# Last gate of a decoder layer: contiguous K chunks and column halves, a row scale behind the next tile's split, scatter indices copied ahead of the wait

## The chip, the core and the metric

The kernel runs on one NeuronCore of a Trainium2 chip. The metric is the device time in microseconds (us). The profile is one execution taken by the hardware profiler; "TensorE", "VectorE", "ScalarE", "GpSimd" and "SyncE" are PE, DVE, ACT, POOL and SP in its rows, and a Q behind a name (SPq) means the instruction queue of that engine.

## The reference

One layer of a hybrid decoder on x of 512 rows by 1024 columns, all in float32. Only the last part is touched by the gate edit, and only the store of the expert rows by the scatter edit:

```python
h = h + concatenate([y_a, y_b]) @ w_out              # two mixers, 512 + 512 columns
hn = rms_norm(h, g_ffn)
h = h + hier_moe(hn, ...)                            # 32 experts, each row goes to two of them
gate = sigmoid(rms_norm(h, g_ple) @ w_ple_gate)      # w_ple_gate: 1024 x 1024
h = h + (p @ w_ple) * gate                           # p @ w_ple was computed ahead
```

`rms_norm` is `h * rsqrt(mean(h*h) + eps) * g`. The gain `g_ple` varies along K and is multiplied into the weights; the row factor is applied behind the product, as the scale of the sigmoid.

## The kernel before

The 512 rows are four tiles of 128 rows (`NT = 4`, index t), 1024 columns are eight K chunks of 128 (`KD = 8`, index k). The residual `h` stays in SBUF as 128 partitions x 4 tiles x 1024. The engines run in their own program order and meet only at semaphores, so the order of calls in each engine's block is the schedule.

**Experts.** Rounds process one pair of experts with up to 32 rows each; there are 28 rounds in this run. ScalarE evicts a round's result into one half of `ya` (L1108) and adds to `ya_ready_moe`. On GpSimd, `scatter` (L537) waits for that semaphore, copies the round's column of the index table `sidx` into `scol`, waits for the copy, and starts an indirect DMA (L543) of the rows into `y_rows` in DRAM. `gather` does the like for the input rows of a later round (L527), and the two alternate. When the last rounds' scatters have landed, SyncE loads the rows back: `yg[0]`, then the second half of the gate's weights (`load_wpg(1)`, L454), then `yg[1]`, `yg[2]`, `yg[3]` (L462), 1 MB each, the weights 2 MB for each half of 512 columns. The first half of the weights is loaded earlier, behind the expert weights.

**The last gate.** Float32 accuracy comes from three products of fp32r parts: upper times upper, lower weights times upper rows, upper weights times lower rows.

- ScalarE `upper_gate(half)` (L1125) makes the upper part of the gain-scaled weights, eight instructions for each half of 512 columns; VectorE `lower_gate(n)` (L1475) makes the lower part, n = 0 to 7 for the first half, 8 to 15 for the second.
- VectorE `combine(t)` (L1458) adds the two weighted expert rows to `h[:, t]`, two instructions over 1024 columns.
- TensorE `transposes_of_result(t)` (L894) turns the tile by eight transposes into two PSUM banks. The chunk k is made of the columns 8p + k, to match weights that lie with eight successive K rows on one partition.
- ScalarE `upper_result(t)` (L1132) and VectorE `lower_result(t)` (L1481) split the turned tile into `hp_hi` and `hp_lo`, one instruction for each bank.
- TensorE runs 24 matmuls for each tile and half, n = 2t + half, into bank n % 4 (L922 to L924), and turns tile t + 1 between the two halves of tile t. Ahead of the first tile it runs 12 and 10 transposes of the identity (L906, L909).
- ScalarE `squares(2, t)` (L936) sums the squares; VectorE `row_scale(t)` turns them into the row factor by 12 instructions on one column, each waiting for the one before (L1160 to L1166). ScalarE `sigmoids(t)` (L1119) waits for it (`rsp_ready`), and VectorE `finish(t)` multiplies and adds (L1467, L1469). SyncE then stores the tile, the last one in two halves.

VectorE's order is `lower_gate(0..7)`, `combine(0)`, and then for each t:

```python
lower_result(t)
if t + 1 < NT: combine(t + 1)
if t == 0: lower_gate(8..15)
row_scale(t)
if t: finish(t - 1)
```

ScalarE's is `upper_gate(0)`, and for each t `upper_result(t)`, `upper_gate(1)` if t is 0, `squares(2, t)`, `sigmoids(t - 1)`.

Of the kernel before, what the change touches and what calls it, by code (L numbers as in the profile page):

```python
# [21 lines left out]
ALU = mybir.AluOpType  # L22
# [3 lines left out]
P = 128  # L26
S = 512
D = 1024
NT = S // P
KD = D // P  # L30
# [20 lines left out]
def hybrid_layer(nc, x, p, g_mix, w_in, g_v_a, w_s, b_s, g_q, g_k, g_out_a, g_out_b, w_out, g_ffn,  # L51
# [4 lines left out]
    win_v = w_in[0].rearrange("(p k) n -> p k n", k=KD)  # L56
    wout_v = w_out[0].rearrange("(k p) n -> p k n", p=P)
    wple_v = w_ple[0].rearrange("(k p) n -> p k n", p=P)
    wpg_v = w_ple_gate[0].rearrange("(p k) n -> p (k n)", k=KD)
    gate_v = w_gate_e[0].rearrange("e (p k) f -> e p (k f)", k=KD)  # L60
    up_v = w_up_e[0].rearrange("e (p k) f -> e p (k f)", k=KD)
    down_v = w_down_e[0].rearrange("e (c p) d -> e p c d", p=P)
# [8 lines left out]
    with ctx:  # L71
# [9 lines left out]
        def sem(name):  # L81
            return ctx.enter_context(nc.semaphore(name))


        h = sb("h", [P, NT, D])
# [28 lines left out]
        wpg, wpg_lo = tiles(wpg_raw), tiles(fp22("wpg_lo", 12288, 8192))  # L114
        wpg_hi = [tiles(fp22(f"wpg_hi{b}", 20480 + 4096 * b, 4096)) for b in range(2)]
        hp_hi = hi4[:, 0:2048].rearrange("p (b k t) -> p b k t", b=2, k=KD)
        hp_lo = fp22("hp_lo", 24576 + 4096, 2048)[:, :].rearrange("p (b k t) -> p b k t", b=2, k=KD)
# [208 lines left out]
        block_done = sem("block_done")  # L326
        ya_ready_moe = sem("ya_ready_moe")
        y_free = sem("y_free")
        xg_landed = sem("xg_landed")
        xgc_ready = sem("xgc_ready")  # L330
        h2_ready = sem("h2_ready")
# [20 lines left out]
        def _(sp):  # L352
# [34 lines left out]
            for t in range(1, NT):  # L387
# [9 lines left out]
                     (goab[:, 0:4], g_out_a[0].rearrange("(k p) -> p k", p=P)),  # L397
                     (goab[:, 4:8], g_out_b[0].rearrange("(k p) -> p k", p=P)),
                     (g3[:, 1], g_ffn[0].rearrange("(p k) -> p k", k=KD)),
                     (g3[:, 2], g_ple[0].rearrange("(p k) -> p k", k=KD)),  # L400
                     (wr[:, :, 0:NG], w_group[0].rearrange("(p k) n -> p k n", k=KD)),
                     (wr[:, :, NG:], w_expert[0].rearrange("(p k) n -> p k n", k=KD))]
            assert len(small) == N_SMALL
# [45 lines left out]
            refill(0, NPAIR - 4, E - 2)  # L449
            end = sp.value_load(regs[0:1, 3 * NPAIR - 3:3 * NPAIR - 2], min_val=1, max_val=NR)  # L450
            sp.wait_ge(block_done, end)
            wpg_kn = wpg_v.rearrange("p (k n) -> p k n", k=KD)
            def load_wpg(b):
                sp.dma_start(wpg[:, :, 512 * b:512 * b + 512], wpg_kn[:, :, 512 * b:512 * b + 512])\  # L454
                    .then_inc(ld_wpg[b], 16)

            load_wpg(0)
# [18 lines left out]
        def _(pool):  # L476
# [59 lines left out]

            def scatter(r, b):  # L537

                pool.wait_ge(ya_ready_moe, r + 2)
                pool.tensor_copy(scol[:, b:b + 1], sidx[:, bass.ds(r, 1)]).then_inc(column_ready, 1)  # L540
                pool.wait_ge(column_ready, 1)
                pool.sem_clear(column_ready)
                pool.indirect_dma_start(out=y_half, out_offset=bass.IndirectOffsetOnAxis(ap=scol[:, b:b + 1], axis=0),  # L543
                                        in_=ya[:, 512 * b:512 * b + 512], in_offset=None,
                                        bounds_check=2 * PAIRS - 1, oob_is_err=False).then_inc(st_y[b], 16)
# [21 lines left out]
        def _(pe):  # L567
# [325 lines left out]

            def transposes_of_result(t):  # L894

                pe.wait_ge(h2_ready, 2 * t + 2)
                if t:
                    pe.wait_ge(hplo_ready, t)
                rows = h[:, t].rearrange("p (a k) -> p k a", k=KD)
                for j in range(KD):  # L900
                    last = nc.tensor.transpose(ps[4 + j // 4][:, j % 4 * P:j % 4 * P + P], rows[:, j], ident[:, :])  # L901
                last.then_inc(rt_done, 1)

            pe.wait_ge(ld_yg[0], 16)
            for _ in range(12):
# [4 lines left out]
            for t in range(NT):  # L910
                for half in range(2):
                    n = 2 * t + half
                    if half == 0:
                        pe.wait_ge(hplo_ready, t + 1)
                    if n >= 4:
                        pe.wait_ge(sg_ready, n - 3)
                    for k in range(KD):
                        if t == 0:
                            pe.wait_ge(pglo_ready, KD * half + k + 1)
                        c = slice(half * 512, half * 512 + 512)  # L920
                        upper, lower = wpg_hi[half][:, k], wpg_lo[:, k, c]
                        mm(ps[n % 4][:, :], hp_hi[:, t % 2, k], upper, start=(k == 0), stop=False)  # L922
                        mm(ps[n % 4][:, :], hp_hi[:, t % 2, k], lower, start=False, stop=False)  # L923
                        last = mm(ps[n % 4][:, :], hp_lo[:, t % 2, k], upper, start=False, stop=(k == KD - 1))  # L924
                    last.then_inc(pg_done, 1)
                    if half == 0 and t + 1 < NT:
                        transposes_of_result(t + 1)
# [3 lines left out]
        def _(act_e):  # L931
# [193 lines left out]
                    e_.activation(wpg_hi[half][:, k], wpg[:, k, c], ACT.Copy, scale=g3[:, 2, k:k + 1]).then_inc(pghi_ready, 1)  # L1125

            def upper_result(t):
                act_e.wait_ge(rt_done, t + 1)
                if t >= 2:
                    act_e.wait_ge(pg_done, 2 * (t - 1))  # L1130
                for b in range(2):
                    e_.activation(hp_hi[:, t % 2, 4 * b:4 * b + 4], ps[4 + b][:, :].rearrange("p (k t) -> p k t", k=4),  # L1132
                                  ACT.Copy).then_inc(hphi_ready, 1)

# [13 lines left out]
        def _(dve):  # L1148
# [305 lines left out]

            def combine(t):
                dve.wait_ge(ld_yg[t], 16)
                for k in range(2):
                    v.scalar_tensor_tensor(out=h[:, t], in0=yg[t][:, k], scalar=cw[:, k, t:t + 1], in1=h[:, t],  # L1458
                                           op0=ALU.mult, op1=ALU.add).then_inc(h2_ready, 1)
                    dve.wait_ge(h2_ready, 2 * t + k + 1)  # L1460

            def finish(t):
                for half in range(2):
                    n = 2 * t + half
                    dve.wait_ge(sg_ready, n + 1)
                    c = slice(half * 512, half * 512 + 512)
                    v.tensor_tensor(pW[:, t, c], pW[:, t, c], sg[:, n % 2], ALU.mult).then_inc(sg_used, 1)  # L1467
                    dve.wait_ge(sg_used, n + 1)
                    v.tensor_tensor(h[:, t, c], h[:, t, c], pW[:, t, c], ALU.add).then_inc(out_ready, 1)  # L1469
# [8 lines left out]
            def lower_result(t):  # L1478
                for b in range(2):
                    dve.wait_ge(hphi_ready, 2 * t + b + 1)  # L1480
                    ins = v.tensor_tensor(hp_lo[:, t % 2, 4 * b:4 * b + 4],  # L1481
                                          ps[4 + b][:, :].rearrange("p (k t) -> p k t", k=4),
                                          hp_hi[:, t % 2, 4 * b:4 * b + 4], ALU.subtract)
                ins.then_inc(hplo_ready, 1)

            def row_scale(t):
                dve.wait_ge(sq_done[2], t + 1)
                rsqrt(rs[:, 2, t:t + 1], ss3[:, 2, t:t + 1], D, 1)
                dve.sem_inc(rsp_ready, 1)
# [4 lines left out]
            for t in range(NT):  # L1494
                lower_result(t)
                if t + 1 < NT:
                    combine(t + 1)
                if t == 0:
                    for n in range(KD, 2 * KD):
                        lower_gate(n)  # L1500
                row_scale(t)
                if t:
                    finish(t - 1)
            finish(NT - 1)


# [20 lines left out]
```

## Time and profile before

| | |
|---|---|
| time of three runs, median | 588.94 us (588.57 to 591.16) |
| the profiled execution's own time | 586.44 us |
| its span in the trace | 584.7 us (1.7 us of its time lie around the span) |
| TensorE busy | 492.8 us, 84% |
| VectorE busy | 241.8 us, 41% |
| ScalarE busy | 191.4 us, 33% |
| GpSimd busy | 76.9 us, 13% |
| DMA | 141.02 MB, mean 241 GB/s |

The times of the stages lie in the trace from the span's start: the experts end at about 515 us, the gate takes the rest. A busy share is a mean over stages with different limits, so the stage from 513 us to the end has to be read by itself. Matmul ends are modelled, so the start of a matmul is the surer time.

### The profile page before, as it was taken

What the parts mean: (1) busy time and instruction counts of PE and PEld (TensorE: products, weight loads), DVE (VectorE), ACT (ScalarE), POOL (GpSimd) and SP (SyncE); (2) the same over time, 40 slices, a digit from 0 to 9 for tenths busy, and PEclk for the clock granted to TensorE, in tenths of its full rate; (3) what the DMA queues carried; (4) which work ended last, traced back from release to release, by engine and by line L of the source; (5) the groups of instructions that cost most, each with busy time, mean ns of one, the idle gap of its engine ahead of it and who ended that gap; (6) DMA issues with size and microseconds to landing.
All of it is one profiled execution on the core that took longest, in us unless ns stands there. A gap on an engine that the chain in (4) does not pass through costs nothing. (4 is left out here: it accounts for less than half of the span.)

```text
span 584.7 us, 10509 instructions
## 1 busy us (share of the span) xinstructions
PE 492.8 (84%) x3941; PEld 331.1 (57%) x3942; DVE 241.8 (41%) x585; ACT 191.4 (33%) x378; POOL 76.9 (13%) x136
## 2 busy tenths in 40 slices
PE   6999999999876989987688889889876548838896
PEld 6888877777535868853244445445432224417685
DVE  4389562579564255466111111111110001155972
ACT  5464348869773211113111111111110001156220
POOL 2000000000000000001133333333331103310000
PEclk9999999999987889989799999999997779969999
DMA  8530312030440340069999999999999999957001
GB/s 327 152 135 10 144 35 111 22 123 2 183 177 0 127 162 36 37 283 410 356 408 423 424 424 424 371 416 410 361 421 425 427 423 424 389 207 296 36 37 72
DMA packets 39656, 141.02 MB, mean 241 GB/s; under 512 B 8880, under 2 KB 9904, under 8 KB 31440
## 3 DMA queue, kind: packets, MB, share of 16 engines
q1 hardware_dynamic: 34544, 131.77, 56.4%
q0 software_dynamic: 4800, 8.41, 3.8%
q10 hardware_dynamic: 288, 0.53, 0.2%
q8 instruction: 15, 0.25, 0.2%
q14 instruction: 9, 0.07, 0.0%
HBM read 136.48 MB, written 11.53 MB: 253 GB/s over the span
## 5 line engine op out<-in xcount | busy, mean ns | idle before, releaser
L861 PE MATMUL ps<-mem 128*32 128x256 f32 x1792 | 110.4, 401 | 27.9 <-DMA mem<-in_w_up_e 21.6
L861 PEld LDWEIGHTS ps<-mem 128*32 128x32 f32 x1792 | 65.1, 116 | 82.0 <-issue 33.4
L1449 DVE TENSOR_TENSOR mem<-mem,ps 128x128 f32<-128x128 f32 x28 | 8.1, 288 | 192.8 <-ACT mem L1103 192.8
L875 PE MATMUL ps<-mem 128*32 128x512 f32 x448 | 53.9, 596 | 12.8 <-ACT mem L1105 11.9
L596 PE MATMUL ps<-hi,hi 128*128 128x512 f32 x160 | 64.3, 402 | 0.0
L596 PE MATMUL ps<-hi,lo 128*128 128x512 f32 x160 | 62.6, 391 | 0.0
L596 PE MATMUL ps<-lo,hi 128*128 128x512 f32 x160 | 62.3, 390 | 0.0
L1103 ACT ACTIVATE mem<-ps 128x128 f32<-128x128 f32 x28 | 7.8, 278 | 119.6 <-PE ps L861 119.6
L1108 ACT ACTIVATE mem<-ps 128x512 f32 x28 | 16.7, 597 | 63.3 <-PE ps L875 63.3
L516 POOL DMA_INDIRECT mem<-hn_rows,gidx x4 | 4.2, 1046 | 240.5 <-DMA hn_rows<-mem 233.0
L596 PEld LDWEIGHTS ps<-hi,hi 128*128 128x128 f32 x160 | 30.1, 188 | 6.7 <-DVE lo L1181 1.1
L596 PEld LDWEIGHTS ps<-hi,lo 128*128 128x128 f32 x160 | 30.0, 188 | 6.5
L596 PEld LDWEIGHTS ps<-lo,hi 128*128 128x128 f32 x160 | 30.1, 188 | 5.7
L1190 DVE SCALAR_TENSOR_TENSOR lo<-raw,g,hi 128x512 fp32r<-128x512 f32 x40 | 27.1, 746 | 13.3 <-ACT hi L949 13.1
L516 POOL DMA_INDIRECT mem<-hn_rows,gcol x28 | 29.4, 1051 | 24.0 <-POOL gcol L532 24.0
L875 PEld LDWEIGHTS ps<-mem 128*32 128x32 f32 x448 | 13.9, 108 | 32.8 <-issue 31.5
L543 POOL DMA_INDIRECT y_rows<-mem,scol x28 | 28.9, 1031 | 24.4 <-POOL scol L540 15.7
L922 PE MATMUL ps<-wpg_hi,hi 128*128 128x512 f32 x64 | 25.4, 397 | 3.4 <-DVE hp_lo L1481 3.4
L974 ACT ACTIVATE mem<-ps,rs 128x512 f32<-128x512 f32 x20 | 13.7, 686 | 40.2 <-PE ps L596 37.6
L949 ACT ACTIVATE hi<-raw,g 128x512 fp32r<-128x512 f32 x40 | 25.3, 713 | 0.0
L923 PE MATMUL ps<-wpg_lo,hi 128*128 128x512 f32 x64 | 25.0, 390 | 0.0
L924 PE MATMUL ps<-wpg_hi,hp_lo 128*128 128x512 f32 x64 | 25.0, 390 | 0.0
(223 smaller groups left out, 758.9 us busy)
## 6 DMA issues: line engine op xcount, KB each, us to landing
mem<-in_w_gate_e SPq DMA_DIRECT2D x13, 2048.0 KB, 18.8
mem<-in_w_up_e SPq DMA_DIRECT2D x13, 2048.0 KB, 24.2
mem<-in_w_down_e SPq DMA_DIRECT2D x26, 1024.0 KB, 23.6
raw<-in_w_in SPq DMA_DIRECT2D x4, 2048.0 KB, 8.0
mem<-in_w_up_e SPq DMA_DIRECT2D x6, 1024.0 KB, 11.3
mem<-in_w_gate_e SPq DMA_DIRECT2D x6, 1024.0 KB, 6.6
mem<-in_w_down_e SPq DMA_DIRECT2D x12, 512.0 KB, 10.3
raw<-in_w_out SPq DMA_DIRECT2D x2, 2048.0 KB, 7.6
```

The costliest lines, as they stand in the source:

```text
L516: pool.indirect_dma_start(out=xg[:, 512 * b:512 * b + 512], out_offset=None, in_=hn_half, in_offset=bass.IndirectOffsetOnAxis(ap=col, axis=0),
L543: pool.indirect_dma_start(out=y_half, out_offset=bass.IndirectOffsetOnAxis(ap=scol[:, b:b + 1], axis=0), in_=ya[:, 512 * b:512 * b + 512], ...
L596: last = mm(ps[4 + m % 2][:, :], a[:, k, t * P:t * P + P], b[:, n % 2, k], start=(k == 0 and a is x_hi and b is win_hi), stop=(k == KD - 1 ...
L861: last = mm(ps[0][64 * c + BLK * s:64 * c + BLK * s + BLK, 0:256], xgT[:, k % 4, at:at + BLK], two[s][:, 0:2, k * FF + c * P:k * FF + c * ...
L875: last = mm(ps[2][64 * half + BLK * s:64 * half + BLK * s + BLK, :], aT[:, 64 * c + BLK * s:64 * c + BLK * s + BLK], two[s][:, 2, c * D + ...
L922: mm(ps[n % 4][:, :], hp_hi[:, t % 2, k], upper, start=(k == 0), stop=False)
L923: mm(ps[n % 4][:, :], hp_hi[:, t % 2, k], lower, start=False, stop=False)
L924: last = mm(ps[n % 4][:, :], hp_lo[:, t % 2, k], upper, start=False, stop=(k == KD - 1))
L949: e_.activation(win_hi[:, n % 2, k], win[:, n % 2, k], ACT.Copy, scale=g3[:, 0, k:k + 1])\
L974: e_.activation(chunks[c][:, t], ps[4 + m % 2][:, :], ACT.Gelu_apprx_tanh if c < 2 else ACT.Copy, scale=rs[:, 0, t:t + 1]).then_inc(proj_e ...
L1108: e_.activation(ya[:, bass.ds(r % 2 * 512, 512)], ps[2][:, :], ACT.Copy).then_inc(ya_ready_moe, 1)
L1190: v.scalar_tensor_tensor(out=win_lo[:, n % 2, k], in0=win[:, n % 2, k], scalar=g3[:, 0, k:k + 1], in1=win_hi[:, n % 2, k], op0=ALU.mult, o ...
```

## The change

Four things are changed; the matmuls, their number and their order stay.

1. **Contiguous K chunks.** `w_ple_gate` and `g_ple` are laid out with K row k * 128 + p on partition p, so chunk k of the tile is the contiguous block of 128 columns of `h`. A load of one weight half is still 1024 pieces of 2 KB, but successive pieces of a partition are 128 rows (512 KB) apart in DRAM and not one row (4 KB), and neighbouring partitions one row apart and not eight. The gain's load has pieces of 4 bytes in place of 32.
2. **Column halves.** With it the tile can be handled by column halves: `combine` is four instructions of 512 columns, the transposes come as two groups of four, each with its own waits and its own signal, `lower_result` signals each bank, and the matmuls of the first half wait for `hp_lo` at k = 0 and at k = 4.
3. **Row scale.** In VectorE's loop `row_scale(t)` no longer stands ahead of the next tile's `lower_result(t + 1)`; it follows `combine(t + 2)`, directly ahead of `finish(t)`.
4. **Scatter.** The copy of the index column comes ahead of the wait for the rows; a semaphore increment that nobody waits for stands behind the wait.

```diff
-    wpg_v = w_ple_gate[0].rearrange("(p k) n -> p (k n)", k=KD)
+    wpg_v = w_ple_gate[0].rearrange("(k p) n -> p k n", p=P)
...
-                     (g3[:, 2], g_ple[0].rearrange("(p k) -> p k", k=KD)),
+                     (g3[:, 2], g_ple[0].rearrange("(k p) -> p k", p=P)),
...
             def scatter(r, b):
-                pool.wait_ge(ya_ready_moe, r + 2)
                 pool.tensor_copy(scol[:, b:b + 1], sidx[:, bass.ds(r, 1)]).then_inc(column_ready, 1)
                 pool.wait_ge(column_ready, 1)
                 pool.sem_clear(column_ready)
+                pool.wait_ge(ya_ready_moe, r + 2)
+                pool.sem_inc(ya_taken, 1)
                 pool.indirect_dma_start(...)
...
             def transposes_of_result(t):
-                pe.wait_ge(h2_ready, 2 * t + 2)
-                if t:
-                    pe.wait_ge(hplo_ready, t)
-                rows = h[:, t].rearrange("p (a k) -> p k a", k=KD)
-                for j in range(KD):
-                    last = nc.tensor.transpose(ps[4 + j // 4][:, j % 4 * P:j % 4 * P + P], rows[:, j], ident[:, :])
-                last.then_inc(rt_done, 1)
+                for part in range(2):
+                    pe.wait_ge(h2_ready, 4 * t + 2 * part + 2)
+                    if t:
+                        pe.wait_ge(hplo_ready, 2 * t - 1 + part)
+                    for j in range(4):
+                        last = nc.tensor.transpose(ps[4 + part][:, j * P:j * P + P],
+                                                   h[:, t, (4 * part + j) * P:(4 * part + j) * P + P], ident[:, :])
+                    last.then_inc(rt_done, 1)
...
-                    if half == 0:
-                        pe.wait_ge(hplo_ready, t + 1)
                     for k in range(KD):
+                        if half == 0 and k % 4 == 0:
+                            pe.wait_ge(hplo_ready, 2 * t + k // 4 + 1)
...
             def upper_result(t):
-                act_e.wait_ge(rt_done, t + 1)
                 for b in range(2):
+                    act_e.wait_ge(rt_done, 2 * t + b + 1)
...
             def combine(t):
-                for k in range(2):
-                    v.scalar_tensor_tensor(out=h[:, t], in0=yg[t][:, k], scalar=cw[:, k, t:t + 1], in1=h[:, t],
-                                           op0=ALU.mult, op1=ALU.add).then_inc(h2_ready, 1)
-                    dve.wait_ge(h2_ready, 2 * t + k + 1)
+                for half in range(2):
+                    c = slice(half * 512, half * 512 + 512)
+                    for k in range(2):
+                        v.scalar_tensor_tensor(out=h[:, t, c], in0=yg[t][:, k, c], scalar=cw[:, k, t:t + 1],
+                                               in1=h[:, t, c], op0=ALU.mult, op1=ALU.add).then_inc(h2_ready, 1)
+                        dve.wait_ge(h2_ready, 4 * t + 2 * half + k + 1)
...
             def lower_result(t):
                 for b in range(2):
                     dve.wait_ge(hphi_ready, 2 * t + b + 1)
-                    ins = v.tensor_tensor(...)
-                ins.then_inc(hplo_ready, 1)
+                    v.tensor_tensor(...).then_inc(hplo_ready, 1)
...
-                row_scale(t)
                 if t:
+                    row_scale(t - 1)
                     finish(t - 1)
+            row_scale(NT - 1)
             finish(NT - 1)
```

## Rows read from the trace of the kernel before

**Rows 1.** Chain that ended last, from the last scatter: start us, us, what.

```profile
516.15 2.70 DMA y_rows<-mem,scol
...
519.95 13.62 DMA mem<-y_rows
536.23 5.39 DVE wpg_lo L1475 x8
541.62 0.07 DVE ss L1160
...
543.96 1.30 DVE hp_lo L1481 x2
...
579.85 0.24 PE ps L924
...
581.56 0.69 DVE h L1469
```

**Rows 2.** TensorE in order of time: start us, us, what [idle before].

```profile
529.74 0.50 PE L922 MATMUL ps<-wpg_hi,hi 128*128 128x512 f32 x1 [0.99 <-DVE hp_lo L1481]
...
536.25 1.16 PE L901 MATMUL ps<-ident,h 128*128 128x128 f32 x8 [0.73 <-DVE h L1458]
...
537.16 0.48 PE L922 MATMUL ps<-wpg_hi,hi 128*128 128x512 f32 x1
...
542.49 0.39 PE L924 MATMUL ps<-wpg_hi,hp_lo 128*128 128x512 f32 x1
...
545.30 0.50 PE L922 MATMUL ps<-wpg_hi,hi 128*128 128x512 f32 x1 [2.42 <-DVE hp_lo L1481]
...
551.68 0.48 PE L922 MATMUL ps<-wpg_hi,hi 128*128 128x512 f32 x1
```

**Rows 3.** VectorE and ScalarE in order of time, from the second combine.

```profile
533.59 2.60 DVE L1458 SCALAR_TENSOR_TENSOR h<-mem,cw,h 128x1024 f32<-128x1024 f32 x2 [3.90 <-DMA mem<-y_rows]
...
543.95 1.27 ACT L1119 ACTIVATE mem<-ps,rs 128x512 f32<-128x512 f32 x2 [4.32 <-issue]
```

**Rows 4.** Groups by line and shape, 516 to 585 us: busy us, mean ns | idle before.

```profile
L1475 DVE SCALAR_TENSOR_TENSOR wpg_lo<-wpg_raw,g,wpg_hi 128x512 fp32r<-128x512 f32 x16 | 10.8, 745 | 5.8 <-ACT wpg_hi L1125 5.8
L1458 DVE SCALAR_TENSOR_TENSOR h<-mem,cw,h 128x1024 f32<-128x1024 f32 x8 | 10.3, 1282 | 4.4 <-DMA mem<-y_rows 4.2
```

**Rows 5.** GpSimd, last gather and scatter, and the eviction of ScalarE between them.

```profile
513.57 1.05 POOL L516 DMA_INDIRECT mem<-hn_rows,gcol  x1 [0.84 <-POOL gcol L532]
515.10 0.18 POOL L540 COPY scol<-sidx 128x1 uint32 x1 [0.48 <-ACTq L1110]
516.15 1.03 POOL L543 DMA_INDIRECT y_rows<-mem,scol  x1 [0.87 <-POOL scol L540]
...
514.34 0.60 ACT L1108 ACTIVATE mem<-ps 128x512 f32 x1 [2.26 <-PE ps L875]
```

**Rows 6.** An early gather without an index copy, and the VectorE copy that releases it.

```profile
283.14 0.42 DVE L1434 COPY mem<-mem 128x512 f32<-128x512 f32 x1
...
284.32 1.00 POOL L516 DMA_INDIRECT mem<-hn_rows,gidx  x1 [1.30 <-DVE mem L1434]
```

**Rows 7.** Stretches: TensorE, its loads, VectorE, ScalarE, GpSimd, clock, DMA share, GB/s.

```profile
524.00:527.00 3.00, 3.00 (x16) 2.78 (x17) 2.41 (x2) 0.00 (x0) 0.00 (x0) 0.57 0.88 252
527.00:530.00 3.00, 2.01 (x17) 1.77 (x17) 1.29 (x2) 1.09 (x2) 0.00 (x0) 1.00 1.06 412
...
541.00:545.00 4.00, 1.88 (x9) 1.22 (x7) 3.46 (x15) 1.05 (x2) 0.00 (x0) 1.00 0.00 0
```

**Rows 8.** DMA issues: count, KB each, median us to landing.

```profile
raw<-in_w_in SPq DMA_DIRECT2D x4, 2048.0 KB, 8.0
...
raw<-in_w_out SPq DMA_DIRECT2D x2, 2048.0 KB, 7.6
```

**Rows 9.** SyncE's queue in the first 85 us.

```profile
20.95 0.92 SPq L405 DMA_DIRECT2D g<-in_g_ple  x1
...
36.89 48.09 SPq L408 DMA_DIRECT2D raw<-in_w_in  x3
```

More of the change, by code:

```diff
@@ L328, in hybrid_layer @@
         y_free = sem("y_free")
+        ya_taken = sem("ya_taken")
         xg_landed = sem("xg_landed")
@@ L451, in _ @@
             sp.wait_ge(block_done, end)
-            wpg_kn = wpg_v.rearrange("p (k n) -> p k n", k=KD)
             def load_wpg(b):
-                sp.dma_start(wpg[:, :, 512 * b:512 * b + 512], wpg_kn[:, :, 512 * b:512 * b + 512])\
+                sp.dma_start(wpg[:, :, 512 * b:512 * b + 512], wpg_v[:, :, 512 * b:512 * b + 512])\
                     .then_inc(ld_wpg[b], 16)
@@ L1480, in lower_result @@
                     dve.wait_ge(hphi_ready, 2 * t + b + 1)
-                    ins = v.tensor_tensor(hp_lo[:, t % 2, 4 * b:4 * b + 4],
-                                          ps[4 + b][:, :].rearrange("p (k t) -> p k t", k=4),
-                                          hp_hi[:, t % 2, 4 * b:4 * b + 4], ALU.subtract)
-                ins.then_inc(hplo_ready, 1)
+                    v.tensor_tensor(hp_lo[:, t % 2, 4 * b:4 * b + 4], ps[4 + b][:, :].rearrange("p (k t) -> p k t", k=4),
+                                    hp_hi[:, t % 2, 4 * b:4 * b + 4], ALU.subtract).then_inc(hplo_ready, 1)
             def row_scale(t):
```

## The prediction

> **What bounds the kernel now.** I read the chain that ended last first. From 516.15 us it runs through one engine after the other [rows 1]: the last scatter (2.70 us), the load of `yg[1]` (landed at 533.57, which is 519.95 + 13.62), then VectorE from 533.59 to 545.3, then TensorE without a break until 580.1, and 4.6 us of sigmoid, multiply, add and store. The reader should see in it that the stage from 516 us has three bounds in turn: a transfer, VectorE, TensorE. A gain in one of them counts only while it is the one on the chain.
>
> TensorE in order of time shows where the VectorE part hurts [rows 2]. The matmuls come every 0.227 us. The last one of tile 0 starts at 542.49, so the next could start at 542.72; it starts at 545.30. These 2.58 us are the only long hole behind the first matmul at 529.74. A smaller one ends at 536.25 (0.73 us idle), where the transposes of tile 1 wait for `combine(1)`. Between the two groups of 24 in tile 1 the transposes are part of the stream.
>
> VectorE in order of time explains the hole [rows 1, 3]: `combine(1)` from 533.59, eight instructions of `lower_gate` from 536.23 to 541.6, then `row_scale(0)` until 543.9, and only then `lower_result(1)` from 543.96, for which TensorE waits. Nothing needs the row factor that early: it feeds the sigmoids, which ran at 543.95 [rows 3] and whose results TensorE needs only for a bank of tile 2.
>
> **The change part by part.**
>
> *Row scale.* With `row_scale(0)` moved, `lower_result(1)` follows `lower_gate(15)` directly. Its two instructions take 1.30 us [rows 1], so the first bank is split some 0.7 us behind the end of `lower_gate`. With that end at 541.6 it is there at 542.3, and `hp_lo` is now signalled for each bank, so the stream can go on at 542.72. What is removed is the whole 2.58 us; the limit passes to TensorE, with about 0.4 us to spare. **−2.58 us.**
>
> The 12 linked instructions of the row scale last 2.3 us (541.62 to 543.9) and go behind `combine(2)`. What is late next: `row_scale(0)` ends near 548.5, `sigmoids(0)` 1.27 us later, `finish(0)` near 552.3, `lower_result(2)` has its first bank near 553.0. TensorE asks for it behind tile 1: 542.7 + 24 x 0.227 + 0.8 of transposes (the step from 545.30 to 551.68 is 6.38, of which 24 x 0.227 = 5.45 and 0.93 for transposes and the longer first matmul) + 5.5 = 554.6. So 1.6 us to spare. On ScalarE `sigmoids(0)` stands ahead of `upper_result(2)`, whose transposes end near 549.1; it is some 0.7 us late and inside the same slack. In later tiles all of it is released by TensorE's own groups. Without this cover each further us would come back on the chain.
>
> *Column halves, combine.* Two instructions of 1282 ns become four of 512 columns. The nearest row of the same kind and width is `lower_gate`, 745 ns [rows 4]. The pair takes 2.64 us now (533.59 to 536.23), so 0.04 us for each wait lies between; four linked ones cost 4 x (0.745 + 0.04) = 3.14. **+0.50 us**, on the chain for t = 1 because `lower_gate(8)` waits behind it. Bounds: 0.2 (if 1282 were simply halved, with a few tens of ns for each start) to 0.6.
>
> Here a rule speaks against the change. The row shows two halves at 1.49 us against one whole at 1.28 [rows 4], so 0.42 us for two splits. The Trainium skill, "VectorE: DVE Perf Modes", section on the TRN2 errata, says that the cost is fixed for each instruction, about 151 cycles at 0.96 GHz beside one per element. By it the two extra instructions would cost an estimated 0.31 us, and the sum would be about 0.1 us better. The trace agrees in kind.
>
> *Column halves, TensorE.* For tile 0 the first group of transposes signals early, so ScalarE and VectorE start about half a microsecond earlier, and the matmuls need only half of `hp_lo`. The first matmul could start near 528.5 instead of 529.74 [rows 2]. That is worth nothing: TensorE then waits longer for `combine(1)`, which the transfer of `yg[1]` holds. For tile 1 four transposes are done during `combine(1)`; the other four end about 0.5 us behind it instead of 0.9. The second group of tile 0 then starts with `lower_gate(8)`: 0.745 us behind the combine's end, where the old start was 0.93 behind it (536.23 to 537.16) [rows 2, 3]. With a wait of 0.1, **−0.06 us**. `lower_gate` gives one chunk each 0.67 us (5.39 / 8) [rows 1] and TensorE takes one in 0.68, so the pace holds.
>
> *Scatter.* ScalarE's eviction ends at 514.94; the copy starts at 515.10, the scatter at 516.15: 1.21 us from the rows to the scatter [rows 5]. Where no copy lies between, a gather starts 0.76 us behind its releaser (283.56 to 284.32) [rows 6]. The gather before the last scatter ends at 514.62, so the copy ends near 514.85, ahead of the rows; from a copy's end to an indirect DMA are 0.87 us [rows 5], giving 515.72. Both ways of reading give 0.43; the added increment costs a few hundredths. **−0.40 us**, bounds 0 (if 0.87 is all paid behind the last wait, with the increment) and −0.45. In the other 27 rounds it hides behind the expert weights. The load of `yg` and `load_wpg(1)` follow the scatter, and nothing else is then in flight, so the shift reaches 533.57. GpSimd's queue holds only the next gather behind this wait, as before.
>
> *Layout.* The weight load keeps 2 KB pieces, in other places. The first half lands while the last rounds run and starts `lower_gate(0)`; `combine(0)` has 2 us of cover behind it. The second half lies ahead of `yg[1]` in the queue, so its rate is on the chain. From 524 to 527 us the engines were 88% busy at 252 GB/s, and from 527 at 412 [rows 7]: 3 x (412 − 252) / 412 = 1.2 us are lost while this load starts. If the new places avoid that, up to −1.2. The other bound is from two loads of 2 MB: `w_in` in 2 KB pieces 8.0 us, `w_out`, whose k chunks are also 512 KB apart, 7.6 us [rows 8]. So the new step by itself costs nothing that shows there, and I take 0, with +0.4 as the bound the other way. The gain's load has eight times the pieces; its queue is done near 23 us, 13 us before SyncE's next load at 36.89 [rows 9]. Nothing.
>
> *Sum:* −2.58 + 0.50 − 0.06 − 0.40 = −2.54, say −2.5 us. The profiled execution: 586.44 − 2.5 = 583.9, span 582.2. It ran 2.5 us below the median of three (588.94), so I apply the difference to the median: **586.4 us**. That is −0.43%. A measurement of this kernel tells about 0.5% (2.9 us) from no change, so the forecast stands just inside that line.
>
> **The rivals.**
>
> *The new layout lets `yg[1]` land earlier.* For it: the slow 3 us stand exactly where this load starts. Against it: the load of `yg[0]` ahead of it might be what disturbs, and every start of a transfer may be slow. It would give the −1.2 above: 588.94 − 3.7 = 585.2.
>
> *The new layout is slower.* The mechanism: neighbouring pieces 512 KB apart meet in the same part of the memory and the rate stays at the 252 GB/s of 524 to 527 us for the whole load. 2.1 MB then take 8.3 us and not 5.1 at 412; from 3.2 − 1.2 (already paid) = 2.0 us later on. If the rate went to 150 GB/s, 14.0 us and +7.7: 588.94 − 2.5 + 7.7 = 594.1, slower than before. It decides from +2.5 us, that is 2.1 MB in 8.8 us, 239 GB/s. Against it is `w_out` [rows 8]. The Trainium skill, "DMA: Bandwidth & Descriptors", in its table of latency and other measured facts, has copies with rows 512 KiB apart at 207 GB/s where 214 was full, and 103 at 4 MiB. By this the load would lose an estimated 3%, 0.15 us.
>
> *The clock.* TensorE is idle longer before tile 1's transposes, from about 534 to 536.3 with four transposes between. The granted clock stayed 1.00 (2.4 GHz) over the 2.4 us hole at 543 [rows 7], and was 0.57 on average from 524 to 527, after a far longer idle time. If it fell to 1.2 GHz there, some 3 us of matmuls would take twice as long: +1.5, 587.9.
>
> *A new wait in VectorE's order.* If the row scale, sigmoid and finish of tile 0 take over 1.6 us more than I count, `lower_result(2)` is late. Each instruction there has a row, so little speaks for it; 1 us over gives 587.4.
>
> **Chances.** The forecast 0.56 (of it 0.18 beyond −0.5%, as its centre is 0.4 us from the line), earlier `yg[1]` 0.20 (nearly all beyond), clock 0.08, new wait 0.07, slower layout 0.07 (half of it above the old time by over 0.5%), the rest spread. So faster 0.37, within 0.5% 0.58, slower 0.05. The range reaches from 585.0 (the earlier `yg[1]`) to 588.3 (the clock case with the scatter's gain at 0).
>
> **What would show it.** No idle time of TensorE near 542.5, `lower_result(1)` directly behind `lower_gate(15)`; `combine` as four instructions of near 0.75 us; the last scatter 0.75 us behind its rows; the first gate matmul near 528.5; TensorE unbroken from 536.9 to 577.7. It would be wrong if `yg[1]` landed elsewhere than near 533.2, which is the one number on the chain that no count of instructions fixes.

## The result, and the profile after

The first timing gave 583.33 us (median of 4 runs, 580.45 to 583.73) against 588.83 us for the kernel before (4 runs, 588.57 to 591.16): ratio 0.9881, 95% interval 0.9837 to 0.9926. The forecast of 586.4 and its range (585.0 to 588.3) lie above it. A second timing with more runs gave 583.51 us (12 runs, 581.38 to 585.5) against 587.55 us (19 runs, 582.89 to 590.13): ratio 0.9933, interval 0.9906 to 0.9959, that is −3.9 us (−2.4 to −5.5). So the changed kernel kept its time (583.33 and 583.51 us), while the kernel before has medians of 587.4 to 587.7 in its larger samples: its first four runs were high.

The profiled execution took 582.93 us, span 581.1 us: 3.5 us less than the profiled one of before, where 2.5 were forecast.

Chain that ended last, of the changed kernel:

```profile
515.86 2.70 DMA y_rows<-mem,scol
...
519.04 0.47 SPq L454
...
519.56 12.72 DMA mem<-y_rows
...
532.31 0.76 DVE h L1462
...
535.46 0.76 DVE wpg_lo L1479
...
536.26 0.50 PE ps L924
```

The same issue of the weights' load (`load_wpg(1)`, L454) in the chain of before:

```profile
519.34 0.56 SPq L454
```

The load of `yg[1]` lands 12.72 us behind its issue, where [rows 1] has 13.62, and the issue of the weights' load ahead of it takes 0.47 us and not 0.56. VectorE is on the chain for 3.95 us, where it was for 11.7. From 536.26 on TensorE has the chain, until the last sigmoid, multiply and add. VectorE and ScalarE of the changed kernel in order of time:

```profile
532.31 3.12 DVE L1462 SCALAR_TENSOR_TENSOR h<-mem,cw,h 128x512 f32<-128x512 f32 x4 [2.90 <-DMA mem<-y_rows]
535.46 5.39 DVE L1479 SCALAR_TENSOR_TENSOR wpg_lo<-wpg_raw,g,wpg_hi 128x512 fp32r<-128x512 f32 x8
540.76 1.28 DVE L1485 TENSOR_TENSOR hp_lo<-ps,hi 128x512 fp32r<-128x512 f32 x2
541.96 3.11 DVE L1462 SCALAR_TENSOR_TENSOR h<-mem,cw,h 128x512 f32<-128x512 f32 x4
...
547.53 1.26 ACT L1121 ACTIVATE mem<-ps,rs 128x512 f32<-128x512 f32 x2 [9.46 <-issue]
```

`lower_result(1)` (L1485) follows `lower_gate` at once, as forecast; in [rows 1] 2.3 us of row scale lie between. `combine` takes 3.12 us, where [rows 3] has 2.60. TensorE of the changed kernel:

```profile
526.13 1.91 PE L902 MATMUL ps<-ident,h 128*128 128x128 f32 x8
527.84 1.89 PE L911 MATMUL ps<-ident 128*128 128x128 f32 x10
529.49 0.48 PE L924 MATMUL ps<-wpg_hi,hi 128*128 128x512 f32 x1
...
535.05 1.08 PE L902 MATMUL ps<-ident,h 128*128 128x128 f32 x8
536.26 0.50 PE L924 MATMUL ps<-wpg_hi,hi 128*128 128x512 f32 x1
...
541.67 0.39 PE L926 MATMUL ps<-wpg_hi,hp_lo 128*128 128x512 f32 x1
541.90 0.39 PE L924 MATMUL ps<-wpg_hi,hi 128*128 128x512 f32 x1
```

The hole that ended at 545.30 in [rows 2] is gone: the last matmul of tile 0 starts at 541.67, the first of tile 1 at 541.90. GpSimd and ScalarE at the last scatter of the changed kernel:

```profile
514.37 0.20 POOL L539 COPY scol<-sidx 128x1 uint32 x1
515.86 1.03 POOL L544 DMA_INDIRECT y_rows<-mem,scol  x1 [1.29 <-ACTq L1112]
...
514.38 0.60 ACT L1110 ACTIVATE mem<-ps 128x512 f32 x1 [2.55 <-PE ps L876]
```

From the rows (514.98) to the scatter are 0.88 us and not the 1.21 of [rows 5].

**One measure for all kernels below.** The whole times of one kernel spread over 3 to 9 us. Most of that lies ahead of the stage that is changed: the last eviction of the experts ended at 514.94 us in the profile of before, and anywhere from 511.91 to 520.48 in the others, though little ahead of it differs: GpSimd's index copy, the small load of the gain and the pattern of the first weight half's load, issued near 491 us. So the profiles are compared by the time from the end of that eviction to the end of VectorE's last add, "the stage". It is 67.31 us before (514.94 to 582.25) and 63.71 us after (514.98 to 578.69): −3.60.

In the table, "half 2" is the second group of 24 matmuls of tile 0, and "tile 1" the first matmul of tile 1.

| kernel | combine(1) starts | tile 0, half 2 starts | tile 1 starts | stage, us | median, us (runs) | ratio to before, interval |
|---|---|---|---|---|---|---|
| before | 18.65 | 22.22 | 30.36 | 67.31 | 587.4 to 587.7 (19 to 35) | |
| before, again | 18.80 | 22.37 | 30.52 | 69.08 | 587.85 (8) | 1.0013, 0.998 to 1.0045 |
| changed | 17.33 | 21.28 | 26.92 | 63.71 | 583.33 (4) | 0.9881, 0.9837 to 0.9926 |
| changed, again | 17.56 | 21.51 | 27.16 | 63.95 | 583.51 (12) | 0.9933, 0.9906 to 0.9959 |
| new load alone | 17.64 | 22.00 | 29.36 | 66.35 | 586.92 (12) | 0.9991, 0.9958 to 1.0025 |
| row scale alone | 18.82 | 22.40 | 28.11 | 65.06 | 584.46 (12) | 0.9962, 0.9933 to 0.9991 |
| scatter alone | 18.37 | 21.94 | 30.08 | 67.03 | 588.49 (12) | 1.0010, 0.9975 to 1.0045 |
| changed, old load | 18.44 | 22.40 | 29.59 | 66.38 | 583.69 (12) | 0.9943, 0.9911 to 0.9975 |
| the same, again | 18.21 | 22.17 | 27.78 | 64.58 | 586.18 (8) | 0.9957, 0.9926 to 0.9988 |
| the same, filled | 18.31 | 22.26 | 27.85 | 64.64 | 582.69 (2) | 0.9897, 0.9847 to 0.9948 |
| changed, whole combine | 17.32 | 21.05 | 26.59 | 63.39 | 582.53 (7) | 0.9912, 0.9880 to 0.9943 |
| before, hole filled | 18.47 | 22.16 | 30.19 | 67.18 | 586.35 (12) | 0.9969, 0.9941 to 0.9997 |
| before, hole doubled | 18.60 | 22.18 | 32.64 | 72.27 | 591.56 (9) | 1.0072, 1.0045 to 1.0098 |
| yg[1] first | 14.38 | 20.93 | 26.47 | 63.27 | 581.4 (6) | 0.9905, 0.9868 to 0.9941 |
| yg[1] first, early warm-up | 14.85 | 20.79 | 26.33 | 63.12 | 582.85 (7) | 0.9929, 0.9898 to 0.9960 |
| the same, no filler | 14.75 | 19.92 | 25.45 | 62.25 | 581.66 (6) | 0.9878, 0.9845 to 0.9911 |
| yg[1] first, no filler | 13.82 | 19.77 | 25.31 | 62.10 | 581.9 (10) | 0.9910, 0.9885 to 0.9936 |

The three columns of starts are us behind the last eviction, one profiled execution each. From the first to the last column the −3.60 of the changed kernel are −1.32 up to `combine(1)`, +0.38 from there to half 2, −2.50 from there to tile 1, and −0.16 behind it. Times of whole runs can't tell 1 us apart here; the stage can, for what happened in that execution.

### The profile page after: what moved, and what is told of

It is laid out like the page before. It is cut to its first block and busy times, and to the rows that moved or that the text cites. A ratio compares the mean times of both kernels' runs of the same rounds, so it can differ in the third digit from the quotient of the medians.

```text
span 581.1 us, 10549 instructions
## 1 busy us (share of the span) xinstructions
PE 494.0 (85%) x3941; PEld 332.2 (57%) x3942; DVE 243.6 (42%) x593; ACT 191.1 (33%) x378; POOL 77.1 (13%) x136
```

## The experiments

**The load's pattern, both ways.** First the kernel before with the new DRAM pattern only, and the changed kernel with the old one only.

```diff
-    wpg_v = w_ple_gate[0].rearrange("(p k) n -> p (k n)", k=KD)
+    wpg_v = w_ple_gate[0].rearrange("(k p) n -> p k n", p=P)
```

> The kernel before with only the DRAM pattern of the gate weights' load changed to the new one, nothing else; the chunks of the tile no longer match the weights, so the gate it computes is another one. Between the two profiled executions the load of yg[1] landed 0.90 us sooner behind its issue (12.72 against 13.62 us). Theory A, the new places spare the slow start of this load: 0.9 to 1.2 us faster, about 587.8, and the first 3 us of the load run near 400 GB/s. Theory B, the load in ordinary executions loses more than in the profiled one, and what the profiles leave unexplained of the 5.5 us lies there: 2 to 3 us faster, about 586. Theory C, the places do nothing and the 0.90 us are chance: no difference.

> The changed kernel with only the old DRAM pattern of the weights' load (eight successive K rows on a partition), all else as changed; the gate it computes is another one. Theory A: 0.9 to 1.2 us slower than the changed kernel, about 584.4. Theory B: 2 to 3 us slower, about 586. Theory C: as the changed kernel, 583.3.

The landing of `yg[1]` behind its issue, from the chains of the kernel before with the new load, and of the changed kernel with the old one:

```profile
518.17 12.71 DMA mem<-y_rows
```

```profile
519.31 13.74 DMA mem<-y_rows
```

With the new pattern it is 12.71 to 12.96 us in three profiles, with the old one 13.44 to 13.76 in eight. Two stretches of the kernel before with the new load (clock, DMA share, GB/s stand last):

```profile
521.00:524.00 3.00, 1.80 (x9) 1.81 (x10) 2.65 (x4) 0.00 (x0) 0.00 (x0) 0.50 1.01 385
524.00:527.00 3.00, 3.00 (x15) 2.78 (x14) 0.78 (x1) 0.16 (x1) 0.00 (x0) 0.50 1.06 409
```

The same two of the kernel before with only the scatter changed, and so with the old load:

```profile
521.00:524.00 3.00, 1.84 (x9) 1.84 (x10) 2.96 (x4) 0.04 (x1) 0.00 (x0) 0.50 0.98 326
524.00:527.00 3.00, 3.00 (x21) 2.78 (x20) 0.74 (x1) 0.61 (x2) 0.00 (x0) 0.70 0.99 357
```

The slow start of [rows 7] belongs to the old pattern: 0.5 to 1.05 us from issue to landing, whichever two profiles are compared. In the stage the new load alone is worth 0.96 us against the first profile of before. For the load itself theory A holds. The whole times can't confirm its 0.9 us: the new load alone gives −0.5 us (−2.5 to +1.5), and the changed kernel with the old load has a median of 583.69, nearly theory C's 583.3. They give no support to the 2 to 3 us of theory B.

The changed kernel with the old load took 66.38 us for the stage, 2.7 more than the changed one, and only 1.1 of that is ahead of `combine(1)`. The rest is TensorE's clock. TensorE stood idle behind its first group of 24 matmuls, since `yg[1]` was late and the group had started early:

```profile
533.77 0.39 PE L926 MATMUL ps<-wpg_hi,hp_lo 128*128 128x512 f32 x1
534.67 0.66 PE L902 MATMUL ps<-ident,h 128*128 128x128 f32 x4 [0.51 <-DVE h L1462]
536.24 0.66 PE L902 MATMUL ps<-ident,h 128*128 128x128 f32 x4 [0.92 <-DVE h L1462]
537.03 0.74 PE L924 MATMUL ps<-wpg_hi,hi 128*128 128x512 f32 x1
```

and the granted clock of the stretches behind was 0.69 and 0.74, a mix of its two levels of 1.2 and 2.4 GHz:

```profile
536.00:539.00 3.00, 2.63 (x9) 2.02 (x10) 2.96 (x6) 2.80 (x6) 0.00 (x0) 0.69 0.07 30
539.00:542.00 3.00, 3.00 (x12) 2.36 (x11) 3.00 (x5) 0.00 (x0) 0.00 (x0) 0.74 0.00 0
```

Two more runs of this kernel (the gate that they compute is another one too): once unaltered, and once with 12 identity transposes in that place.

```diff
+                    if t == 0 and half == 0:
+                        for _ in range(12):
+                            nc.tensor.transpose(ps[6][:, 0:P], ident[:, :], ident[:, :])
                     if half == 0 and t + 1 < NT:
                         transposes_of_result(t + 1)
```

> The changed kernel with the old DRAM pattern alone, once more. yg[1] again lands 13.6 to 13.8 us behind its issue against 12.7 to 13.0 with the new pattern. If the clock falls whenever TensorE stands as long as there, 66.4 us from the last eviction to the end; if it depends on the moment, 64.8 to 65.0.

> The changed kernel with the old DRAM pattern of the weights' load and 12 identity transposes behind the first group of 24 matmuls, so that TensorE is busy while it waits for combine(1). In the kernel with the old pattern alone the granted clock was 0.69 and 0.74 from 536 to 542 us and the stage from the last eviction took 66.4 us. If the fallen clock cost 1.5 us, the clock stays at 1.00 and the stage takes 64.8 to 65.0. If the clock is not what cost them, 66.4 again.

64.58 and 64.64 us, the clock at 1.00 in both. The kernel run again stood idle for 0.18 and 0.92 us, where the first had 0.51 and 0.92, so these two don't show by themselves whether the length of the idle time or the moment decides. The kernel without filler, further down, stood for 1.50 and 0.92 us with four transposes between and kept its clock at 1.00: the length alone does not decide. Where the fall came it cost 1.6 us: from the second half of tile 0 to the end are 43.98 us with it and 42.41 and 42.38 without. That the filler prevents it is not shown by one execution, since the unfilled kernel kept its clock too. With the clock kept, the old load costs the changed kernel 0.6 to 0.9 us of the stage.

**Row scale alone.**

```diff
-                row_scale(t)
                 if t:
+                    row_scale(t - 1)
                     finish(t - 1)
+            row_scale(NT - 1)
             finish(NT - 1)
```

> The kernel before with only the row scale moved behind combine(t + 2). The prediction's term: 2.6 us faster than before, about 586.3, and TensorE without a hole near 542.5. If VectorE's order made a new wait, less than 2 us.

Whole time −2.2 us by the ratio (−0.5 to −3.9), stage 65.06. From the second half of tile 0 to tile 1 are 5.71 us, where the kernel before has 8.14: −2.43. VectorE of this kernel:

```profile
535.18 5.39 DVE L1475 SCALAR_TENSOR_TENSOR wpg_lo<-wpg_raw,g,wpg_hi 128x512 fp32r<-128x512 f32 x8
540.49 1.28 DVE L1481 TENSOR_TENSOR hp_lo<-ps,hi 128x512 fp32r<-128x512 f32 x2
```

Here `hp_lo` is signalled only for both banks at 541.77, so 0.15 us of the hole stay (28.11 in the table, where the unbroken pace gives 27.96); the changed kernel, with a signal for each bank, has none.

**Scatter alone.** The diff is the one shown with the change.

> The kernel before with only the copy of the scatter's index column ahead of the wait. The prediction's term: 0.4 us faster, about 588.5, in the profile the last scatter about 0.9 us behind the rows and not 1.21. If the 27 earlier scatters also moved something (the expert rounds), over 1 us faster.

In all profiles with this part the scatter stands 0.88 us behind the last eviction and in all without it 1.21 or 1.22: −0.33. The stage is 67.03, −0.28. That the earlier rounds' scatters gain more than 1 us is not borne out: the whole time is not shorter (+0.6 us, −1.5 to +2.6).

**Whole combine.** `combine` as before, both groups of transposes behind it.

> The changed kernel with combine as two instructions of 1024 columns again, and both groups of transposes behind the second. If the column halves cost what four instructions take more than two, combine(1) ends 0.5 us sooner behind its rows, lower_gate(8) starts sooner, and the stage from the last eviction to the end is 0.3 to 0.5 us shorter than 63.7 us. If the early half of the transposes pays for that, it is the same or longer.

VectorE of this kernel:

```profile
531.51 2.60 DVE L1460 SCALAR_TENSOR_TENSOR h<-mem,cw,h 128x1024 f32<-128x1024 f32 x2 [2.84 <-DMA mem<-y_rows]
534.15 5.39 DVE L1477 SCALAR_TENSOR_TENSOR wpg_lo<-wpg_raw,g,wpg_hi 128x512 fp32r<-128x512 f32 x8
```

Stage 63.39, 0.3 to 0.6 us shorter than the two profiles of the changed kernel; by whole times the two can't be told apart. So in these profiles the column halves of `combine` are a loss by themselves: the 0.5 us that four instructions take more stand on the chain, and the earlier transposes gain nothing for it. Not all of the 0.5 us comes back, as the limit passes to TensorE: its own stream from the first gate matmul (14.69 us behind the eviction) sets the start of the second half (21.05) here.

**The changed kernel and the kernel before, again.**

> The changed kernel once more, unaltered. The first timing gave 5.5 us between the medians, from 4 runs each; the profiles give 3.6 us from the last eviction of the experts to the end (67.3 against 63.7 us). Theory A, the last stage holds all of the effect and the rest was the spread of 4 runs, whose times differ ahead of the last stage: 3.4 to 4.0 us below the kernel before, which in 35 runs has a median of 587.42, so 583.4 to 584.0. Theory B, ordinary executions gain more than profiled ones: about 5 us or more below it, 582.

> The kernel before, once more. If the stage behind the last eviction is steady and the spread of whole times lies ahead of it, it takes 67.0 to 67.6 us again while the eviction itself ends anywhere between 513 and 516 us.

The changed kernel repeats (63.95; −3.9 us by the ratio, theory A). The kernel before took 69.08 us for the stage and not 67.31. Its hole was the same 2.42 us, but behind it the clock fell:

```profile
542.00:545.00 3.00, 1.86 (x6) 1.53 (x7) 2.96 (x4) 1.05 (x2) 0.00 (x0) 0.85 0.00 0
545.00:548.00 3.00, 3.00 (x9) 2.38 (x8) 2.50 (x13) 0.00 (x0) 0.00 (x0) 0.58 0.00 0
```

From tile 1's first matmul to the end are 38.56 us, where the first profile of before has 36.95: 1.6 us. [Rows 7] shows 1.00 over the hole; of the four profiles with the hole as it was (1.6 us long in one, with the new load alone, and 2.4 in the others), one has the fall. The hole of 2.41 or 2.42 us was the same in three of them, so its length alone does not decide here either. The matmuls right behind the hole still came every 0.23 us; about 1 us behind its end they came every 0.43. Two runs to test what the hole does: 18 identity transposes in the hole, and a hole twice as long.

```diff
+                    if t == 1 and half == 0:
+                        for _ in range(18):
+                            nc.tensor.transpose(ps[6][:, 0:P], ident[:, :], ident[:, :])
...
                 row_scale(t)
+                if t == 0:
+                    for _ in range(12):
+                        link(v.tensor_tensor(rt[:, 0:1], rs[:, 2, 0:1], rs[:, 2, 0:1], ALU.mult))
```

> The kernel before with 18 identity transposes at the place where TensorE waits for lower_result(1), some 2 us of work inside the hole of 2.4 us. If the fall of the clock behind the hole is part of the old kernel's time: the clock stays 1.00, the stage from the last eviction takes 67.3 us in this execution, and over many runs the kernel is a little faster than before (0.4 us if one execution in four has the fall). Rival, the fall comes by itself: 69 us can show here too.

> The kernel before with 12 more linked instructions on one column behind row_scale(0), so that the hole grows by 2.3 us. If only the hole counts: stage 69.6 us, 2.3 us slower than before. If a longer hole always takes the clock down: stage 71.2 us, 3.5 to 4 us slower than before, and the granted clock near 0.6 in the 3 us behind it.

TensorE in the filled hole, and two stretches behind the doubled one:

```profile
541.66 2.13 PE L915 MATMUL ps<-ident 128*128 128x128 f32 x18
544.13 0.50 PE L925 MATMUL ps<-wpg_hi,hi 128*128 128x512 f32 x1 [0.34 <-DVE hp_lo L1484]
```

```profile
545.00:548.00 3.00, 3.00 (x7) 2.39 (x8) 2.83 (x6) 0.00 (x0) 0.00 (x0) 0.50 0.00 0
548.00:551.00 3.00, 3.00 (x9) 2.31 (x8) 2.53 (x11) 0.00 (x0) 0.00 (x0) 0.55 0.00 0
```

Filled: stage 67.18, clock 1.00, and the whole time is 1.8 us below before (−0.2 to −3.5), though the work grew and the hole's end did not move. The one profile can't show that the filler prevents the fall, since three of four unfilled ones kept their clock too. Doubled: TensorE idle for 4.76 us, stage 72.27, that is 2.3 us of hole and 2.7 us of clock more than the first profile of before, more than the 71.2 expected even with the fall; whole time +4.2 us (+2.6 to +5.8). So the hole of the kernel before costs its length of 2.4 us (1.6 with the new load) in every profile, and in some a fall of the clock besides.

**A version with a shorter stage than both.** Four kernels, each built on the changed one. In all, `load_wpg(1)` is issued behind `yg[1]`. The second and third start the warm-up at the first `pglo_ready`, with 36 transposes and not 12. The third and fourth leave out the 10 identity transposes behind the first tile's.

```diff
-                if t == 0:
+                if t == 1:
                     load_wpg(1)
...
-            pe.wait_ge(ld_yg[0], 16)
-            for _ in range(12):
+            pe.wait_ge(pglo_ready, 1)
+            for _ in range(36):
...
-            for _ in range(10):
-                nc.tensor.transpose(ps[6][:, 0:P], ident[:, :], ident[:, :])
```

> The changed kernel with yg[1] loaded ahead of the second half of the gate's weights. If the landing of yg[1] is what holds the chain, combine(1) starts some 5 us sooner (near 527) and TensorE is bound by its own stream from the first gate matmul on: the hole ahead of tile 0's second half goes, which is only 0.3 to 0.4 us in the changed kernel's profile (536.26 against 535.9). If the weights, then landing last, take its place as the bound, lower_gate(8) starts near 532 us and nothing is gained or up to 1 us lost.

> As the kernel with yg[1] first, and 36 transposes of the identity ahead of the first tile, started when the first chunk of the lower weights is ready (near 518.6 us) and not 12 when yg[0] has landed. In the changed kernel the granted clock is 0.50 from 524 to 527 us and 0.65 from 527 to 530. If the clock and not only the data sets the start of the first gate matmul, it starts near 527.4 and not 529.5, and the stage from the last eviction is about 2 us shorter than with yg[1] first alone. If the split of the tile (combine, ScalarE, VectorE) sets it, under 0.5 us.

> As the kernel with yg[1] first and the early warm-up, without the 10 identity transposes behind the first tile's. There the first gate matmul stood 4.67 us behind the start of combine(0), right behind these transposes, although hp_lo was ready 0.8 us sooner. Expected: 3.9 us behind combine(0), TensorE's stream of tile 0 as the bound, and 61.6 to 62.3 us from the last eviction to the end if yg[0] lands 8.5 us behind it as in six of eight profiles; in all about 2 us faster than the changed kernel. Rival: the clock falls to 1.2 GHz again in the gaps, and 1 to 1.5 us are lost.

> yg[1] loaded ahead of the second weight half, no identity transposes behind the first tile's, and the warm-up back at its old place and size. If the early transposes of the identity delay yg[0], combine(0) starts 8.5 us behind the last eviction again and not 9.7. If the late landing was chance, this run cannot show it. The first gate matmul comes 5 to 6 us behind combine(0), as the clock is at 1.2 GHz, and the stage takes 62.3 to 63.3 us.

With `yg[1]` first its transfer is off the chain. VectorE and TensorE of that kernel:

```profile
527.98 3.10 DVE L1462 SCALAR_TENSOR_TENSOR h<-mem,cw,h 128x512 f32<-128x512 f32 x4
531.58 5.39 DVE L1479 SCALAR_TENSOR_TENSOR wpg_lo<-wpg_raw,g,wpg_hi 128x512 fp32r<-128x512 f32 x8 [0.50 <-ACT wpg_hi L1127]
...
533.75 1.03 PE L902 MATMUL ps<-ident,h 128*128 128x128 f32 x8
534.53 0.48 PE L924 MATMUL ps<-wpg_hi,hi 128*128 128x512 f32 x1
```

`combine(1)` no longer waits for its rows; it comes 3 us sooner than in the changed kernel and not the 5 expected, as it then follows `lower_result(0)` on VectorE. The second half of tile 0 follows the transposes at once; TensorE is unbroken from its first gate matmul. Its start is then worth something. The 10 identity transposes had held it: without them the first gate matmul comes 13.36 us behind the eviction and not 14.59, with the warm-up at its old place in both. The two kernels without them take 62.25 and 62.10 us for the stage, 1.0 to 1.2 less than with yg[1] first alone (63.27), and the changed kernel 63.71 and 63.95. By whole times they are 5.3 to 7.2 us below before; between each other, against yg[1] first alone and against the changed kernel the intervals overlap, so that they beat the changed kernel is shown by one profile each and not by whole times. With the early warm-up, TensorE of the kernel without filler, and two stretches of it:

```profile
517.76 5.82 PE L908 MATMUL ps<-ident 128*128 128x128 f32 x36 [4.72 <-DVE wpg_lo L1477]
525.08 0.66 PE L902 MATMUL ps<-ident,h 128*128 128x128 f32 x4 [1.50 <-DVE h L1460]
526.66 0.66 PE L902 MATMUL ps<-ident,h 128*128 128x128 f32 x4 [0.92 <-DVE h L1460]
527.38 0.50 PE L922 MATMUL ps<-wpg_hi,hi 128*128 128x512 f32 x1
```

```profile
524.00:527.00 3.00, 1.00 (x7) 0.76 (x8) 2.86 (x5) 0.60 (x1) 0.00 (x0) 1.00 1.03 399
527.00:530.00 3.00, 2.93 (x14) 2.25 (x13) 2.31 (x4) 0.60 (x1) 0.00 (x0) 1.00 1.06 420
```

The first gate matmul comes 3.9 us behind the start of `combine(0)` (9.65 to 13.54 us behind the eviction), as expected, where it is 6.0 in the changed kernel. But in both kernels with the early warm-up `combine(0)` itself started 9.65 and 9.75 us behind the eviction, and 8.5 to 9.05 in all others, so the gain is lost again. The early warm-up with the filler kept gave a stage of 63.12, where about 2 us less than 63.27 were one of the two outcomes expected. With the warm-up back at its old place `combine(0)` started at 8.52, the first gate matmul 4.84 us behind it (5 to 6 expected), and the stage was 0.2 us under the expected 62.3 to 63.3. `yg[0]` was issued at the same distance from the eviction in all of them; its transfer took 6.08 and 5.98 us with the early warm-up, and 4.89 and 4.85 with yg[1] first and the old one. Whether the early transposes slow that transfer or chance did is left open.

## Why the prediction was wrong

It was wrong in size: the order of events came as forecast, but the term of the layout was put at zero and measured 0.9 us, and the median that the sum was taken from was 1.3 us high. The prediction's own sign of being wrong came: `yg[1]` landed at 532.28 and not near 533.2.

- **Row scale, −2.58.** The hole is gone: −2.43 alone, −2.50 in the changed kernel. The cover was there: `row_scale(0)` behind `combine(2)`, sigmoids at 547.53, `lower_result(2)` ahead of its need. What the step lacked is a second price of the hole: in one of four profiled executions the clock fell behind it, 1.6 us. The rows of the one profile read for the prediction show 1.00, and the prediction looked for the clock only where the change might lower it. It can be a part of why the whole times of before lie above its first profile's; how often it happens in ordinary executions is not measured, and the filled hole's −1.8 us has an interval of −0.2 to −3.5.
- **Layout, 0.** This is the term of the sum that failed. Measured: −0.9 us in the load, −0.09 in its issue, −0.96 in the stage for the new load alone. The prediction had the right row, 1.2 us lost while this load starts, and made it a rival with 0.20; but it took its value from two other loads in the first stage, whose medians from issue to landing say little about how this load starts. The nearest row was the load itself.
- **Combine, +0.50.** Measured +0.52 in VectorE and 0.3 to 0.6 in the stage. The linked pace of 0.785 us for each half, taken from the rows, was right (0.79). The Trainium skill's fixed cost for each instruction ("VectorE: DVE Perf Modes", errata section), by which 0.31 was estimated for the two extra ones, falls short of what they took without their waits, 0.44 us (four of 0.751 against two of 1.282).
- **TensorE's starts.** −0.06 for the second half of tile 0 was right within 0.1: it starts 3.95 us behind `combine(1)`'s start, where the old one starts 3.57 behind it with a combine 0.52 shorter, so −0.14. The first gate matmul was forecast near 528.5 and came at 529.49: the transposes of tile 0 took 1.91 us and the ten behind them 1.89, as the clock was still at 0.50 (524 to 527 us) and 0.65 (527 to 530). It cost nothing on the chain, as said.
- **Scatter, −0.40.** −0.33: from the rows to the scatter 0.88 us and not the 0.76 of a gather without a copy. The added increment lies in these 0.88 us; no run shows what it costs by itself.
- **Sum.** −2.54 forecast for the profiled execution, −3.51 measured (−3.60 in the stage); the load and its issue are 0.99 of that. The step from there to the median added the difference to 588.94, a median of three. Later runs of the same kernel gave 587.4 to 587.7, and the changed kernel stayed at 583.3 to 583.5, so some 1.3 us of the first 5.5 were the sample and not the change.
- **Rivals.** The earlier `yg[1]` came true. The slower layout did not: the trace has 385 and 409 GB/s with the new pattern in stretches where the old one ran at 326 and 357. The Trainium skill's rates for rows 512 KiB apart ("DMA: Bandwidth & Descriptors", latency table), by which +0.15 us was estimated, are for that distance from one partition to the next; here it lies between the pieces of one partition, and neighbouring partitions are 4 KB apart, so they were not a price for this load. The clock rival did not come in the changed kernel, but did in one execution of it with the old load, at its price (1.6 against 1.5). A late `yg[1]` opens that gap, so the faster load may also guard the clock; with one fall in two executions this is not shown. By the Trainium skill, "TensorE: Matmul & The Clock Gate", section on HAM oscillation, waits for data between bursts of matmuls can put the clock back to half; the trace agrees in that one execution.

## What to carry to other kernels

A hole in TensorE's stream has two prices, its length and the clock behind it, and one profile may show only the first; look at the clock in several. Price a transfer on the chain by its own rate from issue to landing, above all while it starts, and not by the medians of others; a slow start may belong to its address pattern. Where the noise of the whole time lies ahead of the changed stage, compare stages between two fixed events. Splitting an instruction in halves costs a start and a wait more for each part (here 0.52 us for a combine); it pays only if the first half releases something on the chain, and here it did not.

## What the runs showed of the hardware

- The same 2 MB in 1024 pieces of 2 KB, with successive pieces of a partition 4 KB apart and partitions 32 KB apart, had a stretch of 3 us at 252 to 326 GB/s in each of nine profiles while its load began; with pieces 512 KB and partitions 4 KB apart, the slowest such stretch of four profiles was 385 to 404. Issuing that load took 0.56 us with the old pattern and 0.47 with the new. What causes either was not tried.
- TensorE's clock after 1.6 to 2.4 us of idle time: 2.4 GHz kept in three of four profiles, 1.2 GHz for a part of the next 5 us in one, 1.6 us lost. After two idle times of 0.51 and 0.92 us with four transposes between: 1.2 GHz for a part of the next 5 us, 1.6 us lost; after 1.50 and 0.92, and after 0.18 and 0.92: 2.4 GHz kept; one execution of each. After 4.8 us, in one execution: 1.2 GHz for over 5 us, 2.7 us lost.
- An index copy of one column ahead of an indirect DMA, once hidden (with a semaphore increment in its place), takes 0.33 us off the way from the data to the DMA, though the copy lasts 0.18.
